# Recurrent layer of a two-block network: where the six input gates, their exponentials and some weight splits stand in the order

## The chip, the cores and the metric

The kernel runs on one core of a Trainium2 chip. The metric is the device time of one launch in microseconds; the times before are the median of three runs. All stretches below are counted from the first instruction of the one profiled execution.

## The reference, cut to what matters

Two recurrent-and-attention layers are followed by two hybrid layers, on 512 tokens of width 1024 in float32. The change touches only the first layer, a gated linear recurrence over 1536 channels:

```python
u = h @ w_in                                    # 1024 -> 2 x 1536
xb, gate = u[..., :1536], u[..., 1536:]
xc = causal_depthwise_conv(xb, conv_w, conv_b)  # 4 taps
r = sigmoid(block_diag_linear(xc, wa, ba))      # 12 blocks of 128
i = sigmoid(block_diag_linear(xc, wx, bx))
log_a = -8 * r * softplus(-a_param)
a = exp(log_a)
bterm = sqrt(-expm1(2 * log_a)) * (i * xc)
hs = associative_scan(a, bterm)                 # h[t] = a[t] h[t-1] + b[t]
y = hs * silu(gate)
x = x + y @ w_out
```

## The kernel before

**Products.** Weights come as a stream of chunks, each 128 x 1024 words (two k-tiles of 512 columns), through a ring of four slots filled by SP's DMA queue. Float32 is multiplied as three passes of a reduced format, so each chunk is split: ACT writes the rounded part `w_hi` (L1006), DVE the rest `w_lo` (L1389), and TensorE (PE) runs 24 matmuls of 512 columns on it (L675 to L677: two k-tiles, four banks, three passes). A product of four chunks fills four of the eight PSUM banks and ends with four evictions on DVE (L1428 for the input products, L1622 for the residual ones), after which the other four banks have been in use for the next product. Activations are split likewise: `y_hi` on ACT (L1033), `y_lo` on DVE (L1433).

**Order.** There is no scheduler: `schedule()` is a list of steps written by hand, and every engine walks the same list, doing its own part of each step, held back by counting semaphores. A step that has chunks first splits as many chunks three places further on in the stream (`split_ahead`, `AHEAD` = 3), so the split of a chunk stands in each engine's queue at the step that uses the third chunk ahead of it. `open_and_close` cuts a product in two halves of two chunks, and steps may be put between the halves: their ACT and DVE work then stands in those queues ahead of the closing half's splits and evictions.

**Recurrent layer.** Channels go in three groups `b` of 512 (four tiles), and each group in two halves, which gives six gates. Per group: the product `x` (branch input) is evicted to `u_pad`; `taps` on ACT (L1127) and `conv` on DVE (L1576, twelve instructions, then `y_hi`/`y_lo`) make `xc`; `gates` is one chunk on PE (12 matmuls, L761 to L763) whose banks ACT evicts by four Sigmoids (L1142). `input_gate` is on ACT two Tanh (L1151), two Exp (L1151) and one Sqrt (L1155), on DVE L1585, L1589, L1591, L1593; `scan` is on DVE L1597 and two scans (L1601). `lru_gate` is the product of the gate branch, with four Silu (L1160) on ACT; `gate_mul` multiplies it by the scan's result (L1606) and splits it for the residual product `residual` with `k="lru"`. All six gates share one set of buffers (`g_r`, `g_i`, `g_t`, `g_d`), so the next gate's Sigmoids wait for this gate's scans. Sigmoid and Tanh, Exp, Sqrt, Silu need four different tables of ACT; each switch is an ACT_TABLE_LOAD that the compiler puts in. Where an instruction with a new table waits for one semaphore, the load stands ahead of the wait; where it waits for several, all waits but one stand ahead of the load.

**Order of PE.** The chunks of this stretch, counted from one: `x` group 1 is 5 to 8, gate 0 is chunk 9, `x` group 2 is 10 to 13, gate 1 is 14, `lru_gate` groups 0, 1 and 2 are 15 to 18, 20 to 23 and 25 to 28 with gate 2 as chunk 19, gate 3 as 24 and gate 4 as 29 behind them; the residual products for groups 0 and 1 are 30 to 33 (first half of the columns), gate 5 is 34, 35 to 38 (second half), and the last product, for group 2, is 39 to 42.

Of the kernel before, what the change touches and what calls it, by code (L numbers as in the profile page):

```python
# [130 lines left out]
class Bind:  # L131
# [14 lines left out]
    "input_gate": {"act_out": 5, "vec": 4},  # L146
# [32 lines left out]
def schedule():  # L179
    def s(kind, chunks=0, turns=0, stats=False, **args):  # L180
        incs = dict(INCS[kind])
        if stats:
            for k, v in STATS.items():
                incs[k] = incs.get(k, 0) + v
            if kind in TOKEN_COLUMNS:
                incs["vec"] += TT
        if "at" in args:
            incs = {"vec": 2, "a_hi": 2, "a_lo": 2}
        if args.get("apart"):
# [26 lines left out]
    def gates(n):  # L216

        at = {"b": n // 2, "half": n % 2}
        return s("gates", 1, 1, **at), s("input_gate", **at), s("scan", **at)
# [4 lines left out]
           *open_and_close("x", s("conv", b=0), b=1), s("taps", b=1), g[0][0], s("conv", b=1, beside=True),  # L224
# [117 lines left out]
def build(nc, stream, xT, vecs, consts, positions, outT):  # L342
    steps = schedule()
    n_chunks = sum(delta(x)["chunk"] for x in steps)
    assert stream.shape[0] == n_chunks + AHEAD

    ctx = ExitStack()
    with ctx:
# [184 lines left out]
        def norm_banks(T):  # L533

            own = 4 * (T.fixed["turn"] % 2)
            return bank[own], bank[own + 1]

# [440 lines left out]
        def split_slots(T, step):  # L978

            for n in range(AHEAD, AHEAD + step.chunks):  # L980
                yield n, (T.fixed["chunk"] + n) % RING


        @block.scalar
        def _(act):
# [5 lines left out]
            def split_ahead(step):  # L991
                opened = part_before[0] == "open"
                if step.chunks:
                    part_before[0] = step.args.get("part")
                for n, slot in split_slots(T, step):
# [10 lines left out]
                    A.activation(w_hi[:, slot, :], w_raw[:, slot, :], ACT.Copy).then_inc(hi_ready, 1)  # L1006
# [123 lines left out]
            def conv(step):  # L1130
                b = step.args["b"]
                for n in range(4):
# [39 lines left out]
            def gate_mul(step):  # L1172
                b, at = step.args["b"], step.args.get("at", 0)
                split_vec(lambda n: gate_t(b, at + n), lambda n: 4 * b + at + n, lambda n: n + 1,
                          2 if "at" in step.args else 4)

# [204 lines left out]
        def _(dve):  # L1381
# [3 lines left out]
            def split_ahead(step, which=slice(None)):  # L1385
                for n, slot in list(split_slots(T, step))[which]:

                    dve.wait_ge(hi_ready, T.value("chunk", n + 1))
                    V.tensor_tensor(w_lo[:, slot, :], w_raw[:, slot, :], w_hi[:, slot, :].bitcast(F32),  # L1389
# [175 lines left out]
            def conv(step):  # L1565
                b = step.args["b"]
                for tap in range(1, CONV1):
                    for n in range(4):
# [3 lines left out]
                        else:  # L1572
# [5 lines left out]
                                               op0=ALU.mult, op1=ALU.add).then_inc(vec, 1)  # L1578
                split_lo(lambda n: xc[:, 4 * b + n, :], lambda n: xc_slot(b, n))

            def input_gate(step):
                blk = 4 * step.args["b"] + 2 * step.args["half"]
                acted(4)

                V.scalar_tensor_tensor(out=g_d, in0=g_d, scalar=1.0, in1=g_t, op0=ALU.add,  # L1585
# [3 lines left out]
                V.scalar_tensor_tensor(out=g_t, in0=g_d, scalar=2.0, in1=g_d, op0=ALU.subtract,  # L1589
                                       op1=ALU.mult).then_inc(vec, 1)  # L1590
                V.tensor_tensor(g_i, g_i, xc[:, blk:blk + 2, :], ALU.mult).then_inc(vec, 1)  # L1591
                got(2)
                V.tensor_scalar(g_d, g_d, -1.0, 1.0, ALU.mult, ALU.add).then_inc(vec, 1)  # L1593
# [10 lines left out]
            def times_and_split(tile, other, slot, count=4):  # L1604
                for n in range(count):
                    V.tensor_tensor(tile(n), tile(n), other(n), ALU.mult).then_inc(vec, 1)  # L1606
                split_lo(tile, slot, count)
# [4 lines left out]
            def gate_mul(step):  # L1612
                b, at = step.args["b"], step.args.get("at", 0)
                times_and_split(lambda n: gate_t(b, at + n), lambda n: xc[:, 4 * b + at + n, :],
                                lambda n: 4 * b + at + n, 2 if "at" in step.args else 4)
# [414 lines left out]
            def emit(step):  # L2030
                closing = step.args.get("part") == "close" and step.kind in ("x", "lru_gate", "residual")
                split_ahead(step, slice(0, step.chunks - 1 if closing else None))
# [5 lines left out]
                if closing:  # L2038
                    split_ahead(step, slice(step.chunks - 1, None))
# [141 lines left out]
```

## Time and profile before

| | |
|---|---|
| median of 3 runs | 2163.13 us (2162.89 to 2163.42) |
| profiled execution, its own time | 2164.05 us |
| span of its instructions | 2162.2 us |
| PE busy | 2134.2 us, 99% of the span |
| DVE, ACT busy | 1299.4 us (60%), 840.9 us (39%) |
| mean granted TensorE clock | 0.996 |

PE is busy almost all the time, so what counts is where it stands idle. A row of a timeline reads: start in us, us from the first start to the last end, engine, source line, operation, tiles written and read, shape, count of equal neighbours, and in brackets the idle time of the engine before it and what ended it. Neighbours on one engine overlap a little: a row of four evictions of some 0.68 us each takes 2.48 us.

### The profile page before, as it was taken

Reading aid. Unit: us, or ns where it says so; the run is one execution under the profiler, and the core shown is the slowest. Engines: PE = TensorE matmul, PEld = TensorE weight load, DVE = VectorE, ACT = ScalarE, POOL = GpSimd, SP = SyncE. Lnnn points to the kernel's source line nnn. Section 1 sums busy time; section 2 is a strip of 40 time slices with the busy share of each in tenths; the row PEclk is TensorE's granted clock in tenths of the full one; section 3 lists DMA queues with packets and bytes.
Section 4 is the critical chain, followed back from the end, with each engine's and each line's share of the span. In section 5 each row is a group of like instructions: output and inputs, shape, how many; then the busy total and the mean of one; then the engine's idle time right before and its main releaser. Section 6 shows DMA issues by size and latency. Waiting matters only on the chain.

```text
span 2162.2 us, 27917 instructions
## 1 busy us (share of the span) xinstructions
PE 2134.2 (99%) x10212; PEld 1855.5 (86%) x10222; DVE 1299.4 (60%) x1854; ACT 840.9 (39%) x1174; POOL 1.4 (0%) x6
## 2 busy tenths in 40 slices
PE   9999999999999999999999999999999999999998
PEld 8787878878888888888888888888888888888887
DVE  8878785768665536656553555766445555553545
ACT  5776573655443313233231323434322234222222
POOL 0000000000000000000000000000000000000000
PEclk9999999999999999999999999999999999999999
DMA  5232222213222233233323323222323233233332
GB/s 180 92 113 95 91 79 74 84 64 112 84 78 98 98 106 99 96 108 98 106 89 110 104 98 108 88 79 79 114 100 102 85 111 112 98 98 107 98 107 78
DMA packets 59512, 211.68 MB, mean 98 GB/s; under 512 B 6736, under 2 KB 7120, under 8 KB 59280
## 3 DMA queue, kind: packets, MB, share of 16 engines
q1 hardware_dynamic: 59040, 208.83, 29.4%
q8 instruction: 70, 1.15, 0.2%
q0 software_dynamic: 224, 1.31, 0.2%
q14 instruction: 34, 0.28, 0.0%
q10 hardware_dynamic: 144, 0.12, 0.0%
HBM read 208.14 MB, written 2.10 MB: 97 GB/s over the span
## 4 chain that ended last, share of the span: by engine, by line
PE 83%; DVE 3%; ACT 1%; issue 1%; DVEq 0%; ACTq 0%
PE bank L675 24%; PE bank L677 24%; PE bank L676 24%; PE bank L670 2%; PE bank L672 2%; PE bank L671 2%; PE bank L855 1%; PE bank L847 1%; ACT arena L1222 0%; PE bank L925 0%; PE bank L924 0%; PE bank L923 0%; DVE w_lo L1389 0%; PE bank L828 0%; PE bank L935 0%
## 5 line engine op out<-in xcount | busy, mean ns | idle before, releaser
L1389 DVE TENSOR_TENSOR w_lo<-w_raw,w_hi 128x1024 fp32r<-128x1024 f32 x387 | 466.8, 1223 | 664.3 <-ACT w_hi L1006 663.1
L1006 ACT ACTIVATE w_hi<-w_raw 128x1024 fp32r<-128x1024 f32 x387 | 402.1, 1053 | 834.9 <-PE bank L677 804.2
L675 PE MATMUL bank<-h_hi,w_hi 128*128 128x512 f32 x1788 | 683.0, 382 | 8.5 <-DVE w_lo L1389 3.6
L676 PE MATMUL bank<-h_lo,w_hi 128*128 128x512 f32 x1788 | 679.0, 380 | 0.0
L677 PE MATMUL bank<-h_hi,w_lo 128*128 128x512 f32 x1788 | 679.0, 380 | 0.0
L675 PE MATMUL bank<-y_hi,w_hi 128*128 128x512 f32 x1048 | 399.4, 381 | 5.3 <-DVE w_lo L1389 3.4
L676 PE MATMUL bank<-y_lo,w_hi 128*128 128x512 f32 x1048 | 398.2, 380 | 0.0
L677 PE MATMUL bank<-y_hi,w_lo 128*128 128x512 f32 x1048 | 398.1, 380 | 0.0
L675 PEld LDWEIGHTS bank<-h_hi,w_hi 128*128 128x128 f32 x1788 | 338.9, 190 | 59.9 <-DVE w_lo L1389 8.8
L676 PEld LDWEIGHTS bank<-h_lo,w_hi 128*128 128x128 f32 x1788 | 339.1, 190 | 48.3 <-issue 1.4
L677 PEld LDWEIGHTS bank<-h_hi,w_lo 128*128 128x128 f32 x1788 | 339.1, 190 | 47.4
L675 PEld LDWEIGHTS bank<-y_hi,w_hi 128*128 128x128 f32 x1048 | 198.8, 190 | 34.9 <-DVE w_lo L1389 4.2
L676 PEld LDWEIGHTS bank<-y_lo,w_hi 128*128 128x128 f32 x1048 | 198.9, 190 | 27.9 <-issue 0.2
L677 PEld LDWEIGHTS bank<-y_hi,w_lo 128*128 128x128 f32 x1048 | 198.9, 190 | 27.9
L1033 ACT ACTIVATE y_hi<-arena 128x512 fp32r<-128x512 f32 (+1 forms) x144 | 86.7, 631 | 192.4 <-DVE arena L2015 90.0
L1428 DVE TENSOR_TENSOR arena<-bank,rms 128x512 f32<-128x512 f32 (+1 forms) x168 | 107.6, 688 | 32.7 <-PE bank L677 32.6
L1433 DVE TENSOR_TENSOR y_lo<-arena,y_hi 128x512 fp32r<-128x512 f32 x128 | 79.8, 686 | 3.8 <-ACT y_hi L1033 3.8
L1622 DVE TENSOR_TENSOR x<-bank,x 128x512 f32<-128x512 f32 x104 | 66.6, 687 | 19.4 <-PE bank L677 19.4
L670 PE MATMUL bank<-w_hi,h_hi 128*128 128x512 f32 x192 | 73.1, 381 | 1.7 <-DVE w_lo L1389 1.7
L671 PE MATMUL bank<-w_lo,h_hi 128*128 128x512 f32 x192 | 72.8, 379 | 0.0
L672 PE MATMUL bank<-w_hi,h_lo 128*128 128x512 f32 x192 | 72.8, 379 | 0.0
L670 PEld LDWEIGHTS bank<-w_hi,h_hi 128*128 128x128 f32 x192 | 36.4, 189 | 7.3 <-DVE w_lo L1389 2.1
(242 smaller groups left out, 1523.6 us busy)
## 6 DMA issues: line engine op xcount, KB each, us to landing
w_raw<-in_stream SPq DMA_DIRECT2D x389, 512.0 KB, 3.3
x<-in_x_t SPq DMA_DIRECT2D x8, 256.0 KB, 7.2
out_t<-x SPq DMA_DIRECT2D x8, 256.0 KB, 2.2
arena<-in_consts POOLq DMA_DIRECT2D x1, 1024.0 KB, 5.1
w_raw<-in_stream SPq DMA_DIRECT2D x2, 256.0 KB, 4.7
arena<-in_positions POOLq DMA_DIRECT2D x1, 256.0 KB, 6.0
vec_t<-in_vecs ACTq DMA_DIRECT2D x1, 112.5 KB, 3.2
ident<-in_consts SPq DMA_DIRECT2D x1, 64.0 KB, 6.2
```

What stands on the lines that cost most here:

```text
L670: pe.matmul(out, a_h[:, t], w_h, start=first, stop=False)
L671: pe.matmul(out, a_h[:, t], w_l, start=False, stop=False)
L672: mm = pe.matmul(out, a_l[:, t], w_h, start=False, stop=last)
L675: pe.matmul(out, w_hi[:, slot, w], streamed(a_h), start=first, stop=False)
L676: pe.matmul(out, w_hi[:, slot, w], streamed(a_l), start=False, stop=False)
L677: mm = pe.matmul(out, w_lo[:, slot, w], streamed(a_h), start=False, stop=last)
L1006: A.activation(w_hi[:, slot, :], w_raw[:, slot, :], ACT.Copy).then_inc(hi_ready, 1)
L1033: A.activation(y_hi[:, slot, :], src, ACT.Copy).then_inc(a_hi, 1)
L1389: V.tensor_tensor(w_lo[:, slot, :], w_raw[:, slot, :], w_hi[:, slot, :].bitcast(F32), ALU.subtract).then_inc(lo_ready, 1)
L1428: V.tensor_tensor(halves(tile(n)), product_bank(n), halves(rms[:, :]), ALU.mult).then_inc(evacuated, 1)
L1433: V.tensor_tensor(y_lo[:, slot(n), :], tile(n), y_hi[:, slot(n), :].bitcast(F32), ALU.subtract).then_inc(a_lo, 1)
L1622: V.tensor_tensor(x_n, product_bank(n), x_n, ALU.add).then_inc(evacuated, 1)
```

## The change

`input_gate` of gates 0 to 4 no longer stands between the halves of the next product but behind its closing half, right ahead of that gate's `scan`; gate 5 stays between the halves. The Tanh and Exp of a gate (`exps`) leave `input_gate`: on ACT they now stand in the step that follows the gate (gates 0 and 1: in `conv`, ahead of its `y_hi`; gates 2, 4 and 5: in `gate_mul`, behind its `y_hi`), and for gate 3, which no such step follows, at the end of its `gates` step. The first chunk of the product behind a `conv` or `gate_mul` marked `beside` is now split within that step (on ACT ahead of everything else of it, on DVE ahead of the last tap, or between the multiplications and the `y_lo`). A gate's chunk is split in 512 columns, its filled half, where it was 1024. In `input_gate` L1593 is gone: the decay that it made is Exp's own output, which L1585's successor no longer overwrites (it writes `g_r`). In the closing half the last split still follows the evictions.

```diff
-    "input_gate": {"act_out": 5, "vec": 4},
+    "input_gate": {"act_out": 1, "vec": 3},
...
+        now = {"exps": n} if n == 3 else {}
+        return (s("gates", 1, 1, **at, **now), s("input_gate", ahead=False, **at), s("scan", **at))
...
-           *open_and_close("x", g[0][1], b=2), s("taps", b=2), g[0][2], g[1][0], s("conv", b=2, beside=True),
-           *open_and_close("lru_gate", g[1][1], b=0), g[1][2], g[2][0], s("gate_mul", b=0, beside=True),
-           *open_and_close("lru_gate", g[2][1], b=1), g[2][2], g[3][0],
-           *open_and_close("lru_gate", g[3][1], b=2), g[3][2], g[4][0], s("gate_mul", b=1, beside=True),
-           *open_and_close("residual", g[4][1], k="lru", b=0, j=0), g[4][2], g[5][0],
-           s("gate_mul", b=2, at=0, beside=True),
+           *open_and_close("x", b=2), s("taps", b=2), g[0][1], g[0][2], g[1][0], s("conv", b=2, beside=True, exps=1),
+           *open_and_close("lru_gate", b=0), g[1][1], g[1][2], g[2][0], s("gate_mul", b=0, beside=True, exps=2),
+           *open_and_close("lru_gate", b=1), g[2][1], g[2][2], g[3][0],
+           *open_and_close("lru_gate", b=2), g[3][1], g[3][2], g[4][0], s("gate_mul", b=1, beside=True, exps=4),
+           *open_and_close("residual", k="lru", b=0, j=0), g[4][1], g[4][2], g[5][0],
+           s("gate_mul", b=2, at=0, beside=True, exps=5),
            *open_and_close("residual", g[5][1], g[5][2], s("gate_mul", b=2, at=2), k="lru", b=0, j=1),
...
+    for n, step in enumerate(lru):
+        if step.args.get("beside") or step.args.get("ahead"):
+            next(after for after in lru[n:] if after.chunks).args["led"] = True
...
-            for n in range(AHEAD, AHEAD + step.chunks):
+            for n in range(AHEAD + bool(step.args.get("led")), AHEAD + step.chunks):
...
-            def input_gate(step):
-                first = 4 * step.args["b"] + 2 * step.args["half"]
+                if "exps" in step.args:
+                    exps(step, 1)
+
+            def exps(step, turns=0):
+
+                first = 2 * step.args["exps"]
                 if first == 0:
                     act.wait_ge(rates_v, RATES_V)
+                act.wait_ge(evacuated, T.value("turn", 4 * turns, 4))
                 for to, scale, func in ((g_t, rate, ACT.Tanh), (g_d, rate_m2, ACT.Exp)):
...
+            def input_gate(step):
                 act.wait_ge(vec, T.value("vec", 2))
                 A.activation(g_t, g_t, ACT.Sqrt, scale=-1.0).then_inc(act_out, 1)
...
+                    if tap == 2 and step.args.get("beside"):
+                        split_ahead(step)
                 split_lo(lambda n: xc[:, 4 * b + n, :], lambda n: xc_slot(b, n))
```

**ACT, from the evictions of `lru_gate` group 0 to the Sigmoids of gate 2, before**, with the semaphores that each row waits for (L1155 is the Sqrt, L1160 the Silu, L1142 the Sigmoid):

```order
L1151 ACT_TABLE_LOAD
L1151 ACTIVATE arena<-arena,rate_m 128x512 x2
L1155 ACT_TABLE_LOAD
L1155 ACTIVATE arena<-arena 128x1024 [waits vec]
L1006 ACTIVATE w_hi<-w_raw 128x1024 [waits raw_loaded3,chunk_used]
L1006 ACTIVATE w_hi<-w_raw 128x1024 [waits raw_loaded0,chunk_used]
L1160 ACT_TABLE_LOAD [waits act_out,a_hi,a_lo,evacuated,vec]
L1160 ACTIVATE arena<-arena 128x512 [waits evacuated] x4
L1006 ACTIVATE w_hi<-w_raw 128x1024 [waits raw_loaded1,bank_ready]
L1142 ACT_TABLE_LOAD [waits act_out,a_hi,a_lo,bank_ready,vec]
```

The same stretch after (L1186 is the Sqrt, L1191 the Silu, L1168 the Sigmoid, L1030 the split of a chunk):

```order
L1030 ACTIVATE w_hi<-w_raw 128x512 [waits raw_loaded2,chunk_used]
L1030 ACTIVATE w_hi<-w_raw 128x1024 [waits raw_loaded3,chunk_used]
L1030 ACTIVATE w_hi<-w_raw 128x1024 [waits raw_loaded0,chunk_used]
L1191 ACT_TABLE_LOAD [waits act_out,a_hi,a_lo,evacuated,vec]
L1191 ACTIVATE arena<-arena 128x512 [waits evacuated] x4
L1186 ACT_TABLE_LOAD [waits act_out,a_hi,a_lo,vec]
L1186 ACTIVATE arena<-arena 128x1024 [waits evacuated]
L1030 ACTIVATE w_hi<-w_raw 128x1024 [waits raw_loaded1,bank_ready]
L1168 ACT_TABLE_LOAD [waits act_out,a_hi,a_lo,bank_ready,vec]
```

The Sqrt has moved from ahead of the two splits to behind the Silu, and its table load now has the wait for DVE (`vec`) ahead of it, where it had none.

**DVE, the same stretch, before** (L1428 are the evictions, L1601 the two scans, L1389 the splits of chunks):

```order
L1433 TENSOR_TENSOR y_lo<-arena,y_hi 128x512 x4
L1389 TENSOR_TENSOR w_lo<-w_raw,w_hi 128x1024 x2
L1585 SCALAR_TENSOR_TENSOR arena<-arena 128x1024
L1589 SCALAR_TENSOR_TENSOR arena<-arena 128x1024
L1591 TENSOR_TENSOR arena<-arena 128x1024
L1593 TENSOR_SCALAR arena<-arena 128x1024
L1389 TENSOR_TENSOR w_lo<-w_raw,w_hi 128x1024
L1428 TENSOR_TENSOR arena<-bank,rms 128x512 x4
L1389 TENSOR_TENSOR w_lo<-w_raw,w_hi 128x1024
L1597 TENSOR_TENSOR arena<-arena 128x1024
L1601 SCALAR_TENSOR_TENSOR arena<-arena 128x512 x2
L1389 TENSOR_TENSOR w_lo<-w_raw,w_hi 128x1024
```

After (L1462 are the evictions, L1637 the scans, L1423 the splits):

```order
L1467 TENSOR_TENSOR y_lo<-arena,y_hi 128x512 x4
L1423 TENSOR_TENSOR w_lo<-w_raw,w_hi 128x512
L1423 TENSOR_TENSOR w_lo<-w_raw,w_hi 128x1024
L1462 TENSOR_TENSOR arena<-bank,rms 128x512 x4
L1423 TENSOR_TENSOR w_lo<-w_raw,w_hi 128x1024
L1621 SCALAR_TENSOR_TENSOR arena<-arena 128x1024
L1625 SCALAR_TENSOR_TENSOR arena<-arena 128x1024
L1629 TENSOR_TENSOR arena<-arena 128x1024
L1633 TENSOR_TENSOR arena<-arena 128x1024
L1637 SCALAR_TENSOR_TENSOR arena<-arena 128x512 x2
L1423 TENSOR_TENSOR w_lo<-w_raw,w_hi 128x1024
```

The three input-gate rows have moved from ahead of the evictions to between the evictions and the scans; the split in the last row stands behind all of them, as it stood behind the scans.

**ACT at gate 3, behind the Sigmoids, before**:

```order
L1142 ACT_TABLE_LOAD
L1142 ACTIVATE arena<-bank,vec_t 128x512 x4
L1006 ACTIVATE w_hi<-w_raw 128x1024 x2
L1151 ACTIVATE arena<-arena,rate 128x512 x2
L1151 ACT_TABLE_LOAD
L1151 ACTIVATE arena<-arena,rate_m 128x512 x2
```

and after:

```order
L1168 ACT_TABLE_LOAD
L1168 ACTIVATE arena<-bank,vec_t 128x512 x4
L1181 ACTIVATE arena<-arena,rate 128x512 x2
L1181 ACT_TABLE_LOAD
L1181 ACTIVATE arena<-arena,rate_m 128x512 x2
L1030 ACTIVATE w_hi<-w_raw 128x1024
L1030 ACTIVATE w_hi<-w_raw 128x512
```

Here the Tanh, the table load and the Exp have moved ahead of the splits of the next product's chunks.

## Rows read from the trace of the kernel before

**Rows 1.** The page's busy time, share of the span and instructions by engine.

```profile
PE 2134.2 (99%) x10212; PEld 1855.5 (86%) x10222; DVE 1299.4 (60%) x1854; ACT 840.9 (39%) x1174; POOL 1.4 (0%) x6
```

**Rows 2.** Timeline of PE: the five idle times inside the recurrent layer.

```profile
77.63 0.46 PE L675 MATMUL bank<-h_hi,w_hi 128*128 128x512 f32 x1 [1.58 <-DVE arena L1428]
...
97.02 0.48 PE L675 MATMUL bank<-h_hi,w_hi 128*128 128x512 f32 x1 [3.62 <-DVE w_lo L1389]
...
132.19 0.45 PE L675 MATMUL bank<-h_hi,w_hi 128*128 128x512 f32 x1 [1.99 <-DVE arena L1428]
...
168.09 0.45 PE L675 MATMUL bank<-y_hi,w_hi 128*128 128x512 f32 x1 [1.84 <-DVE y_lo L1433]
...
210.41 0.80 PE L675 MATMUL bank<-y_hi,w_hi 128*128 128x512 f32 x1 [3.08 <-DVE w_lo L1389]
```

**Rows 3.** Busy time by stretch: engines' busy us (count), PEclk, DMA share, GB/s.

```profile
36.00:75.60 39.60, 39.57 (x184) 34.36 (x183) 35.43 (x47) 25.19 (x33) 0.00 (x0) 1.00 0.33 107
97.00:101.20 4.20, 4.18 (x12) 3.38 (x13) 2.19 (x2) 4.15 (x5) 0.00 (x0) 0.59 0.59 190
...
132.10:136.00 3.90, 3.81 (x18) 3.40 (x19) 3.01 (x5) 3.85 (x6) 0.00 (x0) 1.00 0.39 134
...
210.40:213.90 3.50, 3.49 (x9) 2.83 (x10) 3.50 (x6) 1.54 (x2) 0.00 (x0) 0.52 0.49 150
```

**Rows 4.** Timeline of DVE around the evictions of the first `lru_gate` product.

```profile
100.11 1.23 DVE L1585 SCALAR_TENSOR_TENSOR arena<-arena 128x1024 f32<-128x1024 f32 x1 [2.01 <-ACT arena L1151]
101.37 1.23 DVE L1589 SCALAR_TENSOR_TENSOR arena<-arena 128x1024 f32<-128x1024 f32 x1
...
105.82 2.48 DVE L1428 TENSOR_TENSOR arena<-bank,rms 128x512 f32<-128x512 f32 x4
...
110.32 1.23 DVE L1597 TENSOR_TENSOR arena<-arena 128x1024 f32<-128x1024 f32 x1 [0.89 <-ACT arena L1160]
111.58 2.34 DVE L1601 TENSOR_TENSOR_SCAN arena<-arena 128x512 f32<-128x512 f32 x2
113.84 1.20 DVE L1389 TENSOR_TENSOR w_lo<-w_raw,w_hi 128x1024 fp32r<-128x1024 f32 x1
```

**Rows 5.** Timeline of ACT in the same stretch.

```profile
99.99 1.28 ACT L1155 ACT_TABLE_LOAD   x1
102.63 1.06 ACT L1155 ACTIVATE arena<-arena 128x1024 f32<-128x1024 f32 x1 [1.36 <-DVE arena L1589]
...
106.61 1.28 ACT L1160 ACT_TABLE_LOAD   x1 [1.02 <-DVE arena L1428]
107.90 2.19 ACT L1160 ACTIVATE arena<-arena 128x512 f32<-128x512 f32 x4
110.00 1.04 ACT L1006 ACTIVATE w_hi<-w_raw 128x1024 fp32r<-128x1024 f32 x1
```

**Rows 6.** Timeline of ACT, then of DVE, ahead of the idle time at 168.09.

```profile
162.99 1.28 ACT L1142 ACT_TABLE_LOAD   x1 [2.95 <-DVE arena L1601]
164.28 2.42 ACT L1142 ACTIVATE arena<-bank,vec_t 128x512 f32<-128x512 f32 x4
166.58 2.20 ACT L1033 ACTIVATE y_hi<-arena 128x512 fp32r<-128x512 f32 x4
...
167.26 2.50 DVE L1433 TENSOR_TENSOR y_lo<-arena,y_hi 128x512 fp32r<-128x512 f32 x4 [0.81 <-ACT y_hi L1033]
```

**Rows 7.** Timeline of ACT, then of DVE, ahead of the idle time at 210.41.

```profile
194.07 1.34 ACT L1151 ACTIVATE arena<-arena,rate 128x512 f32<-128x512 f32 x2
195.43 1.28 ACT L1151 ACT_TABLE_LOAD   x1
196.72 1.34 ACT L1151 ACTIVATE arena<-arena,rate_m 128x512 f32<-128x512 f32 x2
...
198.19 1.23 DVE L1585 SCALAR_TENSOR_TENSOR arena<-arena 128x1024 f32<-128x1024 f32 x1 [2.54 <-ACT arena L1151]
```

More of the change, by code:

```diff
@@ L188, in s @@
             incs = {"vec": 2, "a_hi": 2, "a_lo": 2}
+        if "exps" in args:
+            incs["act_out"] = incs.get("act_out", 0) + 4
         if args.get("apart"):
@@ L344, in build @@
     n_chunks = sum(delta(x)["chunk"] for x in steps)
+    half_filled, first_chunk = set(), 0
+    for item in steps:
+        if isinstance(item, Step) and item.kind == "gates":
+            half_filled.add(first_chunk)
+        first_chunk += delta(item)["chunk"]
     assert stream.shape[0] == n_chunks + AHEAD
@@ L536, in norm_banks, with used_columns @@
             return bank[own], bank[own + 1]
+        def used_columns(T, n):
+            return CW // 2 if not T.loops and T.fixed["chunk"] + n in half_filled else CW
         def wait(eng, s, value):
@@ L978, in split_slots, with runs_ahead, next_slot @@
         def split_slots(T, step):
-            for n in range(AHEAD, AHEAD + step.chunks):
+            for n in range(AHEAD + bool(step.args.get("led")), AHEAD + step.chunks):
                 yield n, (T.fixed["chunk"] + n) % RING
+        def runs_ahead(step):
+            return step.args.get("beside") or step.args.get("ahead")
+        def next_slot(T):
+            return AHEAD, (T.fixed["chunk"] + AHEAD) % RING
         @block.scalar
@@ L994, in split_ahead @@
                     part_before[0] = step.args.get("part")
-                for n, slot in split_slots(T, step):
+                for n, slot in [next_slot(T)] if runs_ahead(step) else split_slots(T, step):
                     if n == RING - 1 and not opened:
@@ L1005, in split_ahead @@
                     act.wait_ge(raw_loaded[slot], loaded)
-                    A.activation(w_hi[:, slot, :], w_raw[:, slot, :], ACT.Copy).then_inc(hi_ready, 1)
+                    w = slice(0, used_columns(T, n))
+                    A.activation(w_hi[:, slot, w], w_raw[:, slot, w], ACT.Copy).then_inc(hi_ready, 1)
             def join(step):
@@ L1131, in conv @@
                 b = step.args["b"]
+                if "exps" in step.args:
+                    exps(step)
                 for n in range(4):
@@ L1143, in gates @@
                                      bias=vec_t[:, bias + first + q:bias + first + q + 1]).then_inc(evacuated, 1)
-            def input_gate(step):
-                first = 4 * step.args["b"] + 2 * step.args["half"]
+                if "exps" in step.args:
+                    exps(step, 1)
+            def exps(step, turns=0):
+                first = 2 * step.args["exps"]
                 if first == 0:
                     act.wait_ge(rates_v, RATES_V)
+                act.wait_ge(evacuated, T.value("turn", 4 * turns, 4))
                 for to, scale, func in ((g_t, rate, ACT.Tanh), (g_d, rate_m2, ACT.Exp)):
@@ L1175, in gate_mul @@
                           2 if "at" in step.args else 4)
+                if "exps" in step.args:
+                    exps(step)
             def q_hi_parts(step):
@@ L1385, in split_ahead @@
             def split_ahead(step, which=slice(None)):
-                for n, slot in list(split_slots(T, step))[which]:
+                for n, slot in [next_slot(T)] if runs_ahead(step) else list(split_slots(T, step))[which]:
                     dve.wait_ge(hi_ready, T.value("chunk", n + 1))
-                    V.tensor_tensor(w_lo[:, slot, :], w_raw[:, slot, :], w_hi[:, slot, :].bitcast(F32),
+                    w = slice(0, used_columns(T, n))
+                    V.tensor_tensor(w_lo[:, slot, w], w_raw[:, slot, w], w_hi[:, slot, w].bitcast(F32),
                                     ALU.subtract).then_inc(lo_ready, 1)
@@ L1582, in input_gate @@
                 blk = 4 * step.args["b"] + 2 * step.args["half"]
-                acted(4)
-                V.scalar_tensor_tensor(out=g_d, in0=g_d, scalar=1.0, in1=g_t, op0=ALU.add,
+                acted(0)
+                V.scalar_tensor_tensor(out=g_r, in0=g_d, scalar=1.0, in1=g_t, op0=ALU.add,
                                        op1=ALU.mult).then_inc(vec, 1)
                 got(1)
-                V.scalar_tensor_tensor(out=g_t, in0=g_d, scalar=2.0, in1=g_d, op0=ALU.subtract,
+                V.scalar_tensor_tensor(out=g_t, in0=g_r, scalar=2.0, in1=g_r, op0=ALU.subtract,
                                        op1=ALU.mult).then_inc(vec, 1)
+                if step.args["ahead"]:
+                    split_ahead(step)
                 V.tensor_tensor(g_i, g_i, xc[:, blk:blk + 2, :], ALU.mult).then_inc(vec, 1)
-                got(2)
-                V.tensor_scalar(g_d, g_d, -1.0, 1.0, ALU.mult, ALU.add).then_inc(vec, 1)
             def scan(step):
@@ L1602, in scan, with times_and_split @@
                                          ALU.mult, ALU.add).then_inc(vec, 1)
-            def times_and_split(tile, other, slot, count=4):
+            def times_and_split(tile, other, slot, count=4, between=None):
                 for n in range(count):
                     V.tensor_tensor(tile(n), tile(n), other(n), ALU.mult).then_inc(vec, 1)
+                if between:
+                    between()
                 split_lo(tile, slot, count)
@@ L1614, in gate_mul @@
                 times_and_split(lambda n: gate_t(b, at + n), lambda n: xc[:, 4 * b + at + n, :],
-                                lambda n: 4 * b + at + n, 2 if "at" in step.args else 4)
+                                lambda n: 4 * b + at + n, 2 if "at" in step.args else 4,
+                                (lambda: split_ahead(step)) if step.args.get("beside") else None)
             def residual(step):
@@ L2031, in emit @@
                 closing = step.args.get("part") == "close" and step.kind in ("x", "lru_gate", "residual")
-                split_ahead(step, slice(0, step.chunks - 1 if closing else None))
+                if step.chunks:
+                    split_ahead(step, slice(0, -1 if closing else None))
                 if step.kind in kinds and step.args.get("part") != "open":
@@ L2038, in emit @@
                 if closing:
-                    split_ahead(step, slice(step.chunks - 1, None))
+                    split_ahead(step, slice(-1, None))
             T.walk(dve, steps, emit)
```

3 lines of the change are left out of this document (1 added, 2 removed).

## The prediction

> **What bounds the kernel now.** I read the page first: PE is busy for 99% of the span [rows 1], so only the moments at which PE stands idle can be won or lost. Next come the timeline of PE in the recurrent layer, where the change lies: five idle times, 1.58, 3.62, 1.99, 1.84 and 3.08 us, 12.1 us together [rows 2]. The first and third are released by an eviction on DVE (L1428): the next product may not write its banks yet. The second and fifth are released by a split of weights (w_lo, L1389), the fourth by a split of activations (y_lo, L1433). So in each case DVE came too late, and what must be read is the queue of DVE, and of ACT where DVE waits for it. Third come the busy times by stretch [rows 3]. In an undisturbed one PE starts 184 matmuls in 39.60 us, 0.215 us each, so a chunk of 24 takes 5.16 us and the 12 of a gate 2.58. After the idle time of 3.62 us the granted clock is 0.59 over 4.20 us, after that of 3.08 us 0.52 over 3.50 us, which is the lower of the two levels, 1.2 instead of 2.4 GHz, for most of the stretch; after 1.99 us it stays at 1.00. The 12 and 9 matmuls of the two slow stretches would take 2.58 and 1.94 us at the full clock, so each lost 1.6 us more. What the five places cost together is 12.1 + 3.2 = 15.3 us, 0.7% of the run: that is all that can be won here.
>
> **What the change removes.** The input gate no longer stands on DVE ahead of the closing evictions, so the first and third idle times go: 1.58 + 1.99 us. The cover is the gate's own 2.58 us of matmuls, which PE runs while the four evictions (2.48 us [rows 4]) go on. The second idle time goes because the split now stands ahead of the last tap of conv: four taps and four y_lo fewer stand before it, and I put y_lo alone at 2.50 us [rows 6]. That is 3.62 us and its slow stretch, 1.6 us. Removed: 7.2 + 1.6 = 8.8 us. L1593 and the halves of the gates' chunks that are no longer split are work beside PE and worth nothing by themselves.
>
> **What it adds: a longer chain behind the evictions.** Take the first lru_gate product. Before, its evictions begin at 105.82, so the first ends near 106.5 [rows 4]; ACT loads the Silu table at 106.61 and ends four Silu at 110.09 [rows 5]; DVE waits for them, runs L1597 and the scans to 113.92, and only then the split that ends at 115.04 [rows 4]. From the first eviction that is 8.5 us. PE, which starts the next product with that eviction, has two chunks already split, 10.3 us, and wants the third near 116.9: the split was 1.9 us early. After, the order shows L1585 and L1589 between the Silu and the scan, and the Sqrt behind them. Before, the Sqrt's table load began at 99.99, while DVE ran L1585, and the Sqrt itself at 102.63, right behind L1589 [rows 4, 5]: the load was hidden, since it had no wait in front of it. After, its row carries the wait for DVE, as the Silu's load does, and that one is seen to begin only when its eviction is done, after 1.02 us of idle [rows 5]. So the chain grows by 1.23 + 1.23 + 1.28 + 1.06 us and some hand-overs, 4.9 us, to 13.4 us; nothing hides it, as every next step needs the one before. This is the number on which the forecast rests.
>
> Against it stands a lead: the first eviction no longer holds PE back, so it ends some time before PE restarts. Where the gate's matmuls wait for their own split (the half-size one just ahead of the evictions on DVE), the lead is the gate's 2.58 us less one full split (1.2) and one eviction (0.7), some 0.7 us. Where DVE has nothing else to do, bank 0 is complete 21 matmuls before PE restarts and the lead is near 3.6 us. Before it was about 0.1. Place by place, idle time of PE after the change:
>
> A, the third chunk of lru_gate group 1, and B, of group 2: 4.9 - 1.9 - 0.6 = 2.4 us each; bounds 0 (lead of 3.6) and 3.0 (no lead).
>
> C, the fourth chunk of lru_gate group 2: at gate 3 the Tanh, load and Exp stand ahead of the split. From the end of the scan: table and Sigmoids 1.28 + 2.42 [rows 6], then 1.34 + 1.28 + 1.34 [rows 7], w_hi 1.04 [rows 5], w_lo 1.20 [rows 4], 9.9 us with hand-overs. The third chunk's split ends 1.1 us behind the same scan and PE works 5.2 us on that chunk: 9.9 - 6.3 = 3.6 us idle, if B is late at all.
>
> D, the y_lo of gate_mul group 1, where PE waited 1.84 us: the chain grows by 4.9; and the early split stands ahead of y_hi on ACT and of y_lo on DVE, which makes 1.04 + 1.20 + 0.69 of what was 0.64 + 0.69 [rows 4 to 6], 1.6 us more. C has left DVE idle, so the lead is the full 3.6, 3.5 more than before. 1.84 + 4.9 + 1.6 - 3.5 = 4.8 us.
>
> E, the second chunk of the last product, where PE waited 3.08 us: 4.9 more in gate 4's chain. Gate 5's chain stays between the halves, but one split more stands between its Exp and L1585, which followed each other before [rows 7], and one less ahead of the Tanh: 2.1 - 1.0; and its Sqrt load is exposed too, 1.28 less the 0.7 of L1593. 3.08 + 4.9 + 1.1 + 0.6 - 3.5 = 6.2 us.
>
> Two gates (2 and 3) get their half-size split only when y_lo or the exponentials are done; laid end to end their queues are some 0.4 us late each, 0.8 together, bounds 0 and 2.
>
> C, D and E are as long as the idle times that brought the lower clock, or longer, A and B are not shown either way (1.99 kept the clock, 3.08 lost it; 2.4 is nearer to the first, so I count none). Sum after: 2.4 + 2.4 + 3.6 + 4.8 + 6.2 + 0.8 = 20.2, and three slow stretches of 1.6, 4.8: 25.0 us against 15.3 before. **+9.7 us.** The profiled execution would go from 2164.05 to 2173.8; the median of the runs shown is 0.9 lower, 2163.13, so I forecast **2172.8 us**. Behind the layer nothing changes but the moment at which it starts.
>
> **A rule weighed.** A load of a table is 1.28 us here, and the next instruction follows 0.01 us behind it: 106.61 + 1.28, then 107.90 [rows 5]. The Trainium skill (ScalarE: Activation LUTs, What ACT_TABLE_LOAD costs) gives about 1283 ns for the load and 1380 ns more for a drain, 2.66 us for every switch. On the load the trace agrees, the drain is not seen. If the drain were real at each exposed Sqrt load, A, B, D and once or twice E would grow by 1.4 us each, and the run would end near 2180. The rows show 0.01 us where it would stand, so it gets no chance.
>
> **Rivals.**
> (1) The intended result, faster. If evictions always ended 3.6 us ahead of PE and the Sqrt load were hidden, the chain of 12.1 us would fit beneath 10.3 + 3.6 us, A, B and with them C would vanish, and D and E would stay near 3.4 and 3.6 us. By the same lines that is 7.0 idle + 3.2 slow = 10.2 against 15.3: 5 us faster, 2158. It decides at the lead: above 3.1 us it wins at A and B. For it speaks that L1428 no longer follows the gate; against it the order, in which the gate's own split and the next one stand right ahead of the evictions. Chance 5%.
> (2) No change. The lead is small, but the Sqrt load runs ahead of its wait: 1.3 less at A, B, D, twice that at E. 1.1 + 1.1 + 3.6 + 3.5 + 3.6 + 0.8 and three slow stretches are 18.5 against 15.3, 2166.3. For it: the load did so before [rows 5]; against it: the waits listed at its row and the Silu's load. Chance 10%.
> (3) Slower than forecast: A and B bring the lower clock as well, 3.2 us, and the lead stays near nothing, 1.2: 2177. For it: a longest harmless idle time of only 1.99. Chance 15%.
> The forecast has the other 70%.
>
> **How the numbers follow.** Low end: A, B and the two gates at nothing, 9.7 - 5.6, is 2167.2; a part of that, as C shrinks only if B does, 2168. High end: rival 3 with its bounds, 2177.5. That leaves out rivals 1 and 2. A measurement of this kernel can tell about 0.2%, 4.3 us: slower by more than that (above 2167.5) holds the forecast and rival 3, 85%; within, rival 2, 10%; faster, rival 1, 5%.
>
> **What would show it.** Right: the evictions' idle times (released by L1428's successor L1462) are gone; PE waits for w_lo about 2.4 us twice and 3.6 us once near 110 to 150 us, for y_lo some 5 us near 170, for w_lo some 6 us near 220, with a granted clock near one half behind the last three; ACT shows the Sqrt load beginning only behind L1625, with idle time before it, and not behind the Exp. Wrong: the split behind the scan ends less than 12.5 us after the first eviction, or the first eviction ends more than 3 us ahead of PE's restart in the first two lru_gate rounds. The forecast fails most easily at A and B, which hang on a lead of 0.7 us that no row of before shows.

## The result, and the profile of the changed kernel

The changed kernel takes 2176.33 us (median of four runs, 2175.22 to 2176.77), the kernel before in the same session 2163.28 us. The ratio is 1.0058, 95% interval 1.0046 to 1.0071: **slower by 13.0 us**. The forecast was 2172.8 us: the direction is the one that was forecast, and 3.5 us remain to be explained.

The page's first part, busy time and share of the span by engine:

```profile
PE 2139.3 (98%) x10212; PEld 1856.1 (85%) x10222; DVE 1292.1 (59%) x1848; ACT 838.2 (39%) x1174; POOL 1.4 (0%) x6
```

DVE and ACT have less to do than before (L1593 is gone, and the gates' chunks are split in half the size); PE is busy 5 us longer with the same 10212 matmuls [rows 1]. A busy time that grows with the same count of instructions means slower ones, so the clock has to be looked at, and the idle times. The timeline of PE in the recurrent layer of the changed kernel, its idle times of 0.3 us and more:

```profile
91.08 0.48 PE L690 MATMUL bank<-h_hi,w_hi 128*128 128x512 f32 x1 [0.47 <-DVE w_lo L1423]
...
96.83 0.46 PE L776 MATMUL bank<-y_hi,w_hi 128*128 128x512 f32 x1 [0.30 <-DVE w_lo L1423]
...
112.25 0.48 PE L690 MATMUL bank<-h_hi,w_hi 128*128 128x512 f32 x1 [2.23 <-DVE w_lo L1423]
...
139.18 0.48 PE L690 MATMUL bank<-h_hi,w_hi 128*128 128x512 f32 x1 [1.66 <-DVE w_lo L1423]
...
148.06 0.79 PE L690 MATMUL bank<-h_hi,w_hi 128*128 128x512 f32 x1 [3.44 <-DVE w_lo L1423]
...
174.76 0.76 PE L690 MATMUL bank<-y_hi,w_hi 128*128 128x512 f32 x1 [5.32 <-DVE y_lo L1467]
...
222.32 0.80 PE L690 MATMUL bank<-y_hi,w_hi 128*128 128x512 f32 x1 [6.86 <-DVE w_lo L1423]
```

No eviction ends an idle time any more; of the places in [rows 2] the first and the third are gone. The second is the first row here, before the same matmul (406 start ahead of it in both kernels): 3.62 us have become 0.47. The second row is gate 2, and the last five are the prediction's places A to E. Idle time is 20.3 us where it was 12.1. The busy times by stretch, with the granted clock behind the restarts A to E (columns as in [rows 3]):

```profile
112.20:116.70 4.50, 4.45 (x13) 3.63 (x14) 3.27 (x5) 4.49 (x8) 0.00 (x0) 0.62 0.37 118
139.10:143.00 3.90, 3.82 (x18) 3.37 (x19) 0.02 (x1) 3.86 (x7) 0.00 (x0) 1.00 0.43 134
148.00:154.20 6.20, 6.14 (x15) 4.89 (x16) 1.75 (x3) 1.16 (x2) 0.00 (x0) 0.51 0.69 247
174.70:178.40 3.70, 3.64 (x10) 2.98 (x11) 1.72 (x3) 3.67 (x6) 0.00 (x0) 0.55 0.44 146
222.20:226.00 3.80, 3.68 (x9) 2.99 (x10) 3.80 (x7) 1.65 (x2) 0.00 (x0) 0.52 0.41 138
```

A stretch's length times one minus the granted clock is the time lost in it: 1.7 us behind A, nothing behind B, 3.0 behind C, 1.7 behind D, 1.8 behind E, 8.2 us in all. The two stretches of [rows 3] give 1.7 + 1.7 = 3.4 in the same way. So the layer holds 20.3 + 8.2 = 28.5 us of loss where it held 15.5, and the difference is the 13.0 us of the result. (The two profiled spans differ by 12.0 us only, since that of before has 1.2 us of idle time near 9.9 us that the other lacks.)

Why PE waits is read from DVE and ACT. The timeline of DVE in the changed kernel, from the evictions of the first `lru_gate` product to A, and below it the same evictions and split of the next round, to B:

```profile
97.74 2.47 DVE L1462 TENSOR_TENSOR arena<-bank,rms 128x512 f32<-128x512 f32 x4
...
102.31 1.23 DVE L1621 SCALAR_TENSOR_TENSOR arena<-arena 128x1024 f32<-128x1024 f32 x1 [0.97 <-ACT arena L1191]
103.57 1.23 DVE L1625 SCALAR_TENSOR_TENSOR arena<-arena 128x1024 f32<-128x1024 f32 x1
104.72 1.22 DVE L1629 TENSOR_TENSOR arena<-arena 128x1024 f32<-128x1024 f32 x1
107.48 1.23 DVE L1633 TENSOR_TENSOR arena<-arena 128x1024 f32<-128x1024 f32 x1 [1.54 <-ACT arena L1186]
108.74 2.34 DVE L1637 TENSOR_TENSOR_SCAN arena<-arena 128x512 f32<-128x512 f32 x2
111.00 1.20 DVE L1423 TENSOR_TENSOR w_lo<-w_raw,w_hi 128x1024 fp32r<-128x1024 f32 x1
...
124.39 2.48 DVE L1462 TENSOR_TENSOR arena<-bank,rms 128x512 f32<-128x512 f32 x4
...
137.93 1.20 DVE L1423 TENSOR_TENSOR w_lo<-w_raw,w_hi 128x1024 fp32r<-128x1024 f32 x1
```

and of ACT in the same stretch:

```profile
104.90 1.28 ACT L1186 ACT_TABLE_LOAD   x1 [2.89 <-DVE arena L1625]
106.19 1.06 ACT L1186 ACTIVATE arena<-arena 128x1024 f32<-128x1024 f32 x1
```

This answers to [rows 4, 5]. The first eviction ends at 98.42, the split that PE wants at 112.20: the chain is 13.8 us, where it was 8.5. ACT stands idle for 2.89 us, with nothing to do but load the Sqrt table, and begins that load only when L1625 is done; then DVE stands idle for 1.54 us until the Sqrt is done. PE restarts for A 0.05 us behind the split.

C is read from ACT, behind the Sigmoids of gate 3 (139.37 to 141.79) and up to the restart:

```profile
141.82 1.33 ACT L1181 ACTIVATE arena<-arena,rate 128x512 f32<-128x512 f32 x2
143.18 1.28 ACT L1181 ACT_TABLE_LOAD   x1
144.47 1.33 ACT L1181 ACTIVATE arena<-arena,rate_m 128x512 f32<-128x512 f32 x2
145.71 3.45 ACT L1030 ACTIVATE w_hi<-w_raw 128x1024 fp32r<-128x1024 f32 x4
```

The split of weights, 145.71, has the Tanh, the load and the Exp in front of it, 3.9 us, about as long as PE then waits.

### The profile page after: what moved, and what is told of

The parts are those of the page before. It is cut to its first block, busy times and chain, and to the rows that moved or that the text cites. A ratio compares the mean times of both kernels' runs of the same rounds, so it can differ in the third digit from the quotient of the medians.

```text
span 2174.2 us, 27916 instructions
## 1 busy us (share of the span) xinstructions
PE 2139.3 (98%) x10212; PEld 1856.1 (85%) x10222; DVE 1292.1 (59%) x1848; ACT 838.2 (39%) x1174; POOL 1.4 (0%) x6
## 4 chain that ended last, share of the span: by engine, by line
PE 82%; DVE 3%; ACT 1%; issue 1%; DVEq 0%; ACTq 0%
PE bank L690 24%; PE bank L692 24%; PE bank L691 24%; PE bank L685 2%; PE bank L687 2%; PE bank L686 2%; PE bank L870 1%; PE bank L862 1%; ACT arena L1255 0%; PE bank L940 0%; PE bank L939 0%; PE bank L938 0%; DVE w_lo L1423 0%; PE bank L843 0%; PE bank L950 0%
## 5 line engine op out<-in xcount | busy, mean ns | idle before, releaser
L1423 DVE TENSOR_TENSOR w_lo<-w_raw,w_hi 128x1024 fp32r<-128x1024 f32 x387 | 463.5, 1213 | 681.9 <-ACT w_hi L1030 680.8
L1030 ACT ACTIVATE w_hi<-w_raw 128x1024 fp32r<-128x1024 f32 x387 | 399.9, 1046 | 838.2 <-PE bank L692 807.5
L692 PEld LDWEIGHTS bank<-y_hi,w_lo 128*128 128x128 f32 x1048 | 198.9, 190 | 28.5
L1462 DVE TENSOR_TENSOR arena<-bank,rms 128x512 f32<-128x512 f32 (+1 forms) x168 | 107.6, 688 | 39.8 <-PE bank L692 39.7
L1661 DVE TENSOR_TENSOR x<-bank,x 128x512 f32<-128x512 f32 x104 | 66.6, 687 | 23.2 <-PE bank L692 23.2
```

Source lines behind the costliest of these rows:

```text
L692: mm = pe.matmul(out, w_lo[:, slot, w], streamed(a_h), start=False, stop=last)
L1030: A.activation(w_hi[:, slot, w], w_raw[:, slot, w], ACT.Copy).then_inc(hi_ready, 1)
L1423: V.tensor_tensor(w_lo[:, slot, w], w_raw[:, slot, w], w_hi[:, slot, w].bitcast(F32), ALU.subtract).then_inc(lo_ready, 1)
L1462: V.tensor_tensor(halves(tile(n)), product_bank(n), halves(rms[:, :]), ALU.mult).then_inc(evacuated, 1)
L1661: V.tensor_tensor(x_n, product_bank(n), x_n, ALU.add).then_inc(evacuated, 1)
```

## The experiments

The theory: what stands on DVE and ACT between a closing eviction and the next split is paid for by PE, microsecond for microsecond, the exposed table load included. The rivals: the moved exponentials or the early splits are what costs, or ACT and DVE have slack there and the queue's order alone decides. Line numbers are shifted by a few in some of the kernels; the one with the move alone has those of the kernel before.

**The Sqrt table loaded early.**

```diff
             def input_gate(step):
+                A.activation(small[:, 79:80], eps_t[:, :], ACT.Sqrt)
                 act.wait_ge(vec, T.value("vec", 2))
```

> The changed kernel with one tiny Sqrt of a constant on ACT ahead of the Sqrt's wait, so that the Sqrt table is loaded while DVE still runs the input gate; the result is unchanged. Theory (the chain behind the evictions, Sqrt load included, is what PE waits for): each chain of the lru_gate rounds loses 1.28 us, the last one up to two loads. PE's idle times of 2.23 and 1.66 us in the changed kernel become some 0.9 and 0.4, 5.32 becomes 4.0, 6.86 becomes 4.3 to 5.6, and that of 3.44 us stays, since the exponentials ahead of its split hold no Sqrt. With 0.9 us the clock is kept there, 1.65 us more. In all 6.5 to 8.5 us: 2168 to 2170 us. Rival (the load is hidden or the length of DVE's queue alone decides): no idle time changes by more than 0.3 us, 2176 us. Rival (what costs is the place of the exponentials and splits): the same 2176 us.

Measured: 2166.68 us, ratio to before 1.0014 (1.0005 to 1.0023), 9.7 us less than the changed kernel. The timeline of ACT where the chain to A stands:

```profile
101.05 1.28 ACT L1185 ACT_TABLE_LOAD   x1 [0.17 <-ACT arena L1192]
...
103.70 1.07 ACT L1187 ACTIVATE arena<-arena 128x1024 f32<-128x1024 f32 x1 [1.15 <-DVE arena L1626]
```

and of PE at A, D and E:

```profile
109.77 0.48 PE L690 MATMUL bank<-h_hi,w_hi 128*128 128x512 f32 x1 [0.81 <-DVE w_lo L1424]
...
168.25 0.45 PE L690 MATMUL bank<-y_hi,w_hi 128*128 128x512 f32 x1 [3.95 <-DVE y_lo L1468]
...
213.19 0.48 PE L690 MATMUL bank<-y_hi,w_hi 128*128 128x512 f32 x1 [4.17 <-DVE w_lo L1424]
```

The load now runs while DVE is busy with the input gate, and the Sqrt follows L1626 (the L1625 of above) at once. A is shorter by 1.42 us, D by 1.37, E by 2.69, one load at A and D, two at E. C keeps its 3.43 us, as expected, and B was 1.48 us, where 0.4 was expected (the next section says why). The gain is larger than that of the idle times, 5.7 us from A to E, and the time lies below the expected 2168 us: the clock is kept behind A, which is 1.7 us, and the stretch behind C lost 1.3 us less (columns as in [rows 3]):

```profile
109.70:114.20 4.50, 4.43 (x21) 3.90 (x22) 3.26 (x6) 4.49 (x8) 0.00 (x0) 1.00 0.38 118
144.20:149.10 4.90, 4.89 (x15) 4.02 (x16) 1.69 (x2) 1.11 (x2) 0.00 (x0) 0.65 0.73 233
```

The exposed load is on the path, and hiding it gives back 9.7 of the 13.0 us.

**One load more.** The same tiny instruction as an Exp, behind the wait:

```diff
                 act.wait_ge(vec, T.value("vec", 2))
+                A.activation(small[:, 79:80], eps_t[:, :], ACT.Exp)
                 A.activation(g_t, g_t, ACT.Sqrt, scale=-1.0).then_inc(act_out, 1)
```

> The changed kernel with a tiny Exp of a constant behind the same wait, directly ahead of the Sqrt: one more table load and one tiny instruction, 1.28 + 0.2 us, in each chain behind the evictions. The result is unchanged. Theory (each microsecond in that chain is a microsecond of PE's idle time): 2.23 becomes 3.7, 1.66 about 3.1, 5.32 becomes 6.8, 6.86 becomes 6.9 to 8.3, 3.44 stays; the second may lose the clock for 1.6 us more. 4.5 to 8 us above the changed kernel, 2181 to 2184.5 us. Rival (ACT has slack, DVE's own queue decides): 2176 to 2177 us.

Measured: 2180.44 us, ratio 1.0076 (1.0060 to 1.0091), 4.1 us above the changed kernel. PE at A, B, D and E:

```profile
114.30 0.79 PE L690 MATMUL bank<-h_hi,w_hi 128*128 128x512 f32 x1 [3.73 <-DVE w_lo L1424]
...
142.45 0.48 PE L690 MATMUL bank<-h_hi,w_hi 128*128 128x512 f32 x1 [3.01 <-DVE w_lo L1424]
...
178.23 0.76 PE L690 MATMUL bank<-y_hi,w_hi 128*128 128x512 f32 x1 [6.82 <-DVE y_lo L1468]
...
226.66 0.79 PE L690 MATMUL bank<-y_hi,w_hi 128*128 128x512 f32 x1 [7.31 <-DVE w_lo L1424]
```

A and D grow by 1.50 us, the load's 1.28 and the tiny Exp's 0.20 with their hand-overs: the chain and PE's wait go one to one. E grew by 0.45 only, and ACT at gate 4 tells why:

```profile
195.23 0.20 ACT L1186 ACTIVATE small<-eps_t 128x1 f32<-128x1 f32 x1 [8.46 <-DVE arena L1626]
195.44 1.28 ACT L1187 ACT_TABLE_LOAD   x1
```

No load precedes the tiny Exp there: gates 4 and 5 have no Silu in front, the table of the early Exp is still in place, and each of the two pays 0.20 us. The expectation had overlooked that, and the time is 0.6 us below its range.

**The input gates back between the halves**, the rest of the change kept (the first of five such lines):

```diff
-           *open_and_close("x", b=2), s("taps", b=2), g[0][1], g[0][2], g[1][0], s("conv", b=2, beside=True, exps=1),
+           *open_and_close("x", g[0][1], b=2), s("taps", b=2), g[0][2], g[1][0], s("conv", b=2, beside=True, exps=1),
```

> The changed kernel with the input gates 0 to 4 put back between the halves of the product, ahead of the closing evictions; exponentials and chunk splits stay where the change put them. Theory (the place of the input gates is what costs): the chain from eviction to split is short again, so that the idle times of 2.23, 1.66 and 5.32 us shrink to what gate order leaves; in their place the closing evictions wait behind the input gates again (two places of 1.6 to 2 us before). By the queues of DVE and ACT laid end to end with durations of the profile, 0 to 5 us above the kernel before: 2163 to 2168 us. Rival (the exponentials ahead of the split and the early chunk splits cost, not the gates): 2174 to 2176 us, with the waits for w_lo still there.

Measured: 2167.26 us, ratio 1.0016 (1.0007 to 1.0025). **The move of the input gates alone, in the kernel before**, with Tanh and Exp still inside them (one of five such lines):

```diff
-           *open_and_close("lru_gate", g[1][1], b=0), g[1][2], g[2][0], s("gate_mul", b=0, beside=True),
+           *open_and_close("lru_gate", b=0), g[1][1], g[1][2], g[2][0], s("gate_mul", b=0, beside=True),
```

> The kernel before with one part of the change alone: the five input gates behind the closing evictions; exponentials and splits as before, so the Tanh, the table load and the two Exp of each gate stay inside the input gate and move with it. Theory (every instruction that stands between the closing evictions and the next split is paid for by PE): each of the four chains is longer than in the changed kernel by 1.34 + 1.28 + 1.34 us and the second exponential pair's hand-over, some 4 to 5 us, so 2.2, 1.7 and 5.3 become 6 to 10, in all 10 to 18 us above the changed kernel: 2186 to 2194 us. Rival (the exponentials that the change moved out are what made it slow): at or below the kernel before's 2163 us. Rival (only the lower clock counts, once per idle time): 2176 to 2179 us.

Measured: 2186.79 us, ratio 1.0106 (1.0090 to 1.0121). So the move alone costs 23.2 us, the rest alone 3.7, both together 13.0. The rival that the moved exponentials and splits made the kernel slow falls for the change as a whole: they are what keeps the move from costing 23 us. (At gate 3 it holds, as the run with the late exponentials shows.) What the missing L1593 and the half-size splits are worth by themselves was not measured. The waits of PE between 36 and 290 us in the kernel with the move alone (us in total, times, longest), the row of the splits of weights:

```profile
PE bank L675 <- DVE w_lo L1389: 21.3, 7, 6.0
```

That the rest alone is not free shows in one closing half. ACT, then DVE, of the kernel with the gates back between the halves:

```profile
98.05 1.28 ACT L1186 ACT_TABLE_LOAD   x1 [4.32 <-DVE arena L1625]
...
100.31 1.99 ACT L1030 ACTIVATE w_hi<-w_raw 128x1024 fp32r<-128x1024 f32 x2
...
101.38 1.23 DVE L1423 TENSOR_TENSOR w_lo<-w_raw,w_hi 128x1024 fp32r<-128x1024 f32 x1 [2.29 <-ACT w_hi L1030]
102.52 1.88 DVE L1462 TENSOR_TENSOR arena<-bank,rms 128x512 f32<-128x512 f32 x3
```

A split of weights stands on ACT behind load and Sqrt, DVE waits for it, and the evictions stand behind it on DVE: PE waits 4.20 us for the eviction there.

**No early splits** beside `conv` and `gate_mul`:

```diff
...
-                    if tap == 2 and step.args.get("beside"):
-                        split_ahead(step)
...
-                                (lambda: split_ahead(step)) if step.args.get("beside") else None)
+                                None)
```

> The changed kernel without the early chunk splits beside conv and gate_mul: the next chunk's split stands behind them again. Theory (PE waits where a split stands behind much other work; these splits are the part of the change that helps): the places in front of which a split is taken back get idle time, y_lo near 175 comes about 1.6 us sooner, so part is given back. By the queues laid end to end 4 to 8 us above the changed kernel, 2180 to 2184 us. Rival (the split ahead of y_hi and y_lo is itself the cause of the long idle time near 175): that one falls by 1.6 us and its like near 222, 2172 to 2175 us. Rival (they matter nothing while DVE's chain behind the evictions is the limit): 2176 us.

Measured: 2182.91 us, ratio 1.0092 (1.0076 to 1.0107), 6.6 us above the changed kernel. D falls from 5.32 to 3.75 us, as the prediction's 1.6 us for the split in front of `y_lo` has it, but two waits for `w_lo` behind `conv` and `gate_mul` take its place and more, and ahead of E, which falls to 3.44 us, a third one of 3.34 us; A and B are gone. The first two:

```profile
95.91 0.80 PE L690 MATMUL bank<-h_hi,w_hi 128*128 128x512 f32 x1 [5.53 <-DVE w_lo L1423]
...
127.08 0.80 PE L690 MATMUL bank<-h_hi,w_hi 128*128 128x512 f32 x1 [5.36 <-DVE w_lo L1423]
```

The early splits are a part of the change that helps: without them it costs 6.6 us more.

**Gate 3's exponentials behind the splits** of the next opening half:

```diff
-        now = {"exps": n} if n == 3 else {}
+        now = {}
...
             def emit(step):
                 split_ahead(step)
+                if step.args.get("part") == "open" and "exps" in step.args:
+                    exps(step)
```

> The changed kernel with gate 3's Tanh, table load and Exp moved behind the splits of the next opening half; everything else as changed. Theory (the idle time of 3.44 us near 148 is the three pieces of work that stand ahead of a split on ACT): that idle time goes, and its slow stretch of some 2.9 us with it; the gate that uses the exponentials starts later, so 5.32 us near 175 grows by about 1 us. 2176.3 - 3.4 - 2.9 + 0.9 = 2171, between 2169.5 and 2172.5 us. Rival (the idle time comes from the chain of gate 2, in front of it): it stays, the later exponentials lengthen the next, 2176 to 2178 us. Rival (the slow stretch is due to the idle times before it and not to this one): it stays at 2.9, 2173 to 2175 us.

Measured: 2171.85 us, ratio 1.0037 (1.0024 to 1.0051), 4.5 us less than the changed kernel. C is gone with its slow stretch; D stayed at 5.31, so the guess that it would grow was wrong. In its place B grew. PE at A and B:

```profile
111.84 0.48 PE L693 MATMUL bank<-h_hi,w_hi 128*128 128x512 f32 x1 [2.22 <-DVE w_lo L1428]
...
138.76 0.80 PE L693 MATMUL bank<-h_hi,w_hi 128*128 128x512 f32 x1 [2.84 <-DVE w_lo L1428]
```

and the granted clock behind them (columns as in [rows 3]):

```profile
111.80:116.30 4.50, 4.46 (x21) 3.92 (x22) 3.26 (x5) 4.49 (x8) 0.00 (x0) 1.00 0.38 118
138.70:142.50 3.80, 3.74 (x10) 3.06 (x11) 0.16 (x2) 3.79 (x7) 0.00 (x0) 0.56 0.41 138
```

A is as long as in the changed kernel, 2.22 against 2.23 us, but keeps the full clock here; B is 1.2 us longer and loses it.

**A version that beats both.** The gates between the halves, each with the next chunk's split ahead of its wait, as gate 5 has it:

```diff
-        return (s("gates", 1, 1, **at, **now), s("input_gate", ahead=False, **at), s("scan", **at))
+        return (s("gates", 1, 1, **at, **now), s("input_gate", ahead=True, **at), s("scan", **at))
```

> As the run with the input gates back between the halves, and each of these input gates also takes the next chunk's split at its side (on DVE behind the second scalar_tensor_tensor), as gate 5 does in the changed kernel, so no split waits for a scan. Theory (PE waits for splits that stand behind a long chain; what stands in front of the split decides): the waits for w_lo behind the scans go, the closing evictions wait a little longer (one split, 1.2 us). By the queues laid end to end, 12 to 13 us of idle time in the layer become some 5 to 7 and one slow stretch less: 2154 to 2158 us, faster than both kernels. Rival (the split is only moved from one wait to another, the evictions pay for it): 2163 to 2168 us, as the run without it. Rival (exponentials cost): 2170 or more.

Measured: 2156.91 us, ratio 0.9969 (0.9958 to 0.9980), 10.4 us less than without these splits. ACT at the place of the 4.20 us:

```profile
91.40 1.57 ACT L1030 ACTIVATE w_hi<-w_raw 128x512 fp32r<-128x512 f32 x2
96.33 1.28 ACT L1186 ACT_TABLE_LOAD   x1 [3.36 <-DVE arena L1625]
```

The split, in the first row, is done at 92.97, ahead of ACT's wait of 3.36 us and not behind it, and PE's 4.20 us become 0.88. With the early Sqrt and gate 3's late exponentials added to it:

> The kernel with the input gates between the halves and a split beside each (2156.9 us when it ran), with two more edits: the tiny early Sqrt ahead of the wait, and gate 3's exponentials behind the splits of the next opening half. Theory: the idle time of 1.54 us near 142, which is the wait for the split behind the exponentials, goes; the early table load takes up to 0.9 us from the closing eviction near 100, some 0.4 from that near 125, and little from the others. 2 to 3.5 us less: 2153.5 to 2155 us. Rival (what is won is given back at the next wait, y_lo near 163 or the last product): 2156 to 2157.5 us.

Measured: 2153.22 us, 0.3 us below the expected range, ratio 0.9954 (0.9941 to 0.9968), 10.4 us faster than the kernel before and 23.1 faster than the changed one. Two idle times above 0.5 us are left in the layer:

```profile
122.72 0.45 PE L693 MATMUL bank<-h_hi,w_hi 128*128 128x512 f32 x1 [1.23 <-DVE arena L1468]
...
159.09 0.45 PE L693 MATMUL bank<-y_hi,w_hi 128*128 128x512 f32 x1 [2.46 <-DVE y_lo L1473]
```

## Why the prediction was near, and where it missed

- **What it removes, 8.8 us: 8.3.** The evictions' idle times are gone; the one of 3.62 us has lost its slow stretch and all but 0.47 us.
- **The chain, 13.4 us: 13.8.** All of its parts are there in the order given, the exposed load among them; the 0.4 us are hand-overs between DVE and ACT that were put too low. The load itself is confirmed from both sides, by taking it off the path (1.4 us less at A and D) and by adding another (1.50 more).
- **A 2.4, C 3.6, the smaller waits 0.8: measured 2.23, 3.44 and 0.77.** Only C is near by its own terms. At A the chain was 0.4 us longer than forecast and the lead 0.4 us longer too, so that the two misses cancel. The 0.8 us were meant for gates 2 and 3: gate 2 has 0.30 us and gate 3 nothing, and the other 0.47 us stand at the place that was to be gone. That the sums agree there is luck.
- **B 2.4: 1.66.** The lead was put at 0.7 us. The product whose third chunk is A begins at 99.50, 1.1 us behind the end of the first eviction; that of B begins at 126.99, 1.9 us behind it, while the chain is hardly longer (14.1 us, from 125.07 to 139.13): the slow stretch behind A had held PE back while DVE and ACT went on. Where A keeps the clock (gate 3's exponentials late), the lead at B is 0.7 us and B is 2.84, so the lost clock at A gave 1.2 us back at B.
- **D 4.8 and E 6.2: 5.32 and 6.86.** The two terms were too small by 0.5 and 0.7 us, of which 0.4 is the chain's; the rest was not taken apart.
- **The lower clock, 4.8 us: 8.2. This is the step that failed.** The prediction counted three stretches of 1.6 us and none behind A and B, because 2.4 is nearer to the 1.99 that kept the clock than to the 3.08 that lost it. A lost it at 2.23, 1.7 us, and C's stretch lasted 6.2 us at 0.51 instead of about 3.5, 3.0 us instead of 1.6. These two are 3.1 of the 3.5 us by which the sum was low; the idle times, 20.2 forecast and 20.3 measured, agree in the sum because A, B and C were put too long by as much as D and E were put too short. The measured time is in fact nearer to rival 3's 2177 than to the forecast, but rival 3 had the lower clock at A and B, where B kept the full one, and not the long stretch at C. Why that stretch was long can be read from the moment at which the clock fell. Busy times by stretch, of the changed kernel just ahead of C's restart and of the kernel with the early Sqrt just behind it (columns as in [rows 3]):

```profile
147.20:148.00 0.80, 0.00 (x0) 0.00 (x0) 0.80 (x2) 0.80 (x2) 0.00 (x0) 0.57 0.00 0
...
144.20:145.50 1.30, 1.29 (x6) 1.16 (x7) 1.30 (x2) 1.11 (x2) 0.00 (x0) 1.00 0.23 35
```

Four kernels have 3.43 or 3.44 us of idle time at C. In two the clock fell while PE still stood idle, 0.8 us ahead of the restart in the changed kernel and 1.3 us without the early splits, and 3.0 and 2.8 us were lost behind it; in the other two it fell after the restart, by 1.3 us with the early Sqrt and 0.3 us with one load more, and each lost 1.7 us. What sets that moment stays open.

- **The rule weighed.** The Trainium skill (ScalarE: Activation LUTs, What ACT_TABLE_LOAD costs) adds a drain of about 1380 ns to each load. The Sqrt follows its load at 106.19, 0.01 us behind it, and one more load with its tiny instruction cost 1.50 us at A and D: no drain is seen here.
- **Rivals 1 and 2** fall: they needed a lead above 3.1 us or a load ahead of its wait. Rival 2 describes the kernel with the early Sqrt, and the time that it gave, 2166.3, is close to what that one takes, 2166.68.

## What to carry to other kernels

An instruction moved off the way of one engine lands in some queue in front of something else: look for the split or eviction that stands behind its new place, and add up the chain in front of that, waits and hand-overs included. When an instruction that needs a new ACT table gets a wait, its load may lose its cover with it; a tiny instruction of the same function ahead of the wait gives it back. Work that needs nothing of what a wait is for (here the next chunk's split) belongs in front of that wait, on both engines: this took 10.4 us off the kernel with the gates between the halves.

## What the runs showed of the hardware

Whether TensorE fell to 1.2 GHz behind an idle time was not told by that time's length alone. At A, 2.23 us brought a granted clock of 0.62 over 4.5 us in the changed kernel, and 2.22 us left it at 1.00 with gate 3's exponentials late. Busy times by stretch of the kernel with one load more, behind the 3.01 us at B (columns as in [rows 3]):

```profile
142.40:146.40 4.00, 3.95 (x18) 3.50 (x19) 0.00 (x0) 3.96 (x7) 0.00 (x0) 1.00 0.40 131
```

and of the fastest kernel, behind its 2.46 us:

```profile
159.00:163.30 4.30, 4.21 (x12) 3.40 (x13) 1.75 (x3) 4.27 (x7) 0.00 (x0) 0.60 0.34 126
```

The longer idle time kept the full clock, the shorter one lost it. The Trainium skill (TensorE: Matmul & The Clock Gate, What's actually happening) says that what watches PE's activity runs on freely and is not reset when a kernel starts; that two equal idle times can end differently agrees with it. A forecast for an idle time of this size should carry the lost clock as possible, with its price, and neither as given nor as absent. That price did not follow the idle time either: in the changed kernel it was 3.0 us behind 3.44, 1.7 behind 5.32 and 1.8 behind 6.86.
